# Six extra dense products per round of the banded attention of a decoder trunk

## The chip, the core and the metric

The kernel runs on one core of one Trainium2 chip. The metric is the device time of one execution in microseconds, smaller is better, as the median of several runs. TensorE is called PE here, VectorE DVE, ScalarE ACT, GpSimd POOL and SyncE SP.

PE's clock has two levels, 1.2 and 2.4 GHz. The profile's windows print the granted clock as a share: 0.50 is 1.2 GHz, 1.00 is 2.4 GHz, and anything between is a stretch in which it changed.

## The reference

One inference step of two decoder layers over a prompt of 512 tokens and eight sequences of eight new tokens, all in float32. Layer 0 has a latent attention, layer 1 a banded one; behind each stands a mixer that gathers single experts. The change touches only the banded attention over the prompt:

```
def sink_attention(q, k, v, mask, sinks):
    s = jnp.einsum('nqkgd,nskd->nkgqs', q, k).astype(jnp.float32) * SWA_SCALE
    s = jnp.where(mask[:, None, None], s, NEG_INF)
    ...
    p = jax.nn.softmax(jnp.concatenate([s, sink], axis=-1), axis=-1)[..., :-1]
    return jnp.einsum('nkgqs,nskd->nqkgd', p.astype(v.dtype), v)
```

There are 16 query heads of 64 columns in 4 groups, and each group shares one key head and one value head. A block of 128 queries sees its own 128 keys and the 128 before them.

## The kernel before

The program is a row of blocks, one behind the other: setup, modulation, latent attention (with `mla_prompt`), the mixer of layer 0, then layer 1 with `swa_project`, `swa_prompt`, `swa_sample` and `project_out`, then the mixer of layer 1 and the last norm. All engines meet at the end of a block, so a block that takes longer moves everything behind it.

`swa_prompt` (from L1001) is the block of the change. It goes through four rounds, one for each key head, in a hardware loop on each engine. A round begins with its preparation:

- POOL copies the round's queries and keys out of `qkv` into `qs` and `ks` (L1014, L1015). It may do so as soon as PE has turned those of the round before, since `S_ps` is raised by PE's last transpose.
- PE turns them with 20 transposes against the identity (`pe_prep`, L1017): 4 of the keys into bank 0 (L1020) and 16 of the queries into banks 1 to 4 (L1023). A transpose is called a turn below.
- ACT copies the five banks into SBUF, as `kT` (L1031) and four parts of `qT` (L1033), and raises `S_rd`. These are the turned copies.
- PE waits for `S_rd` (`ready`, L1026) before the first scores.

Then the generic `attend` (L535) runs 16 units (4 query heads times 4 blocks of 128 queries). For each unit PE makes the scores (L593: 64 rows of contraction, 128 or 256 columns out, in one of the banks 2 to 4). DVE adds the mask, takes the maximum and makes the bias (L640 to L644), and ACT takes the exponentials (L624, L625). PE turns the probabilities (L611, into bank 5 or 6), DVE copies them out (L660), and PE multiplies them with the values (L600, into bank 7). DVE scales the result into `o_tok` (L650 to L652). PE asks for scores two units ahead of the values. Every engine works through its own list in order, and semaphores alone tie the lists together. A float32 product of the program is two MATMUL instructions in the trace, a transpose one.

Of the kernel before, what the change touches and what calls it, by code (L numbers as in the profile page):

```python
# [89 lines left out]
def wait_apart(eng, sem, value, settled):  # L90


    if isinstance(value, int):
        eng.wait_ge(sem, value)
        return
    value = eng.to_reg(value)
    eng.wait_ge(*settled)
    eng.wait_ge(sem, value)
# [776 lines left out]
def swa(nc, a, o, scratch, sbuf, sem, bank, x, ident, mod, stat, rstd, junk, tiles):  # L875

    s = ExitStack()
    o_tok = sbuf(s, "o_tok1", [P, NT, D])
    qkv = sbuf(s, "qkv", [P, NT, SWA_N])
    swa_project(nc, a, o, sbuf, sem, bank, x, ident, mod, stat, rstd, junk, tiles, qkv)  # L880
    swa_prompt(nc, a, sbuf, sem, bank, ident, qkv, o_tok)
    swa_sample(nc, a, o, scratch, sbuf, sem, bank, ident, qkv, o_tok)
    project_out(nc, a["swa_w_o"][0], "so_", sbuf, sem, bank, x, ident, mod, junk, NT, o_tok)
    s.close()
# [116 lines left out]
def swa_prompt(nc, a, sbuf, sem, bank, ident, qkv, o_tok):  # L1001

    s = ExitStack()
    qs = sbuf(s, "wt_qs", [P, NTP, GRP * HD])
    ks = sbuf(s, "wt_ks", [P, NTP, HD])
    qT = sbuf(s, "wt_qT", [HD, GRP, SEQ])
    kT = sbuf(s, "wt_kT", [HD, SEQ])
    band = sbuf(s, "wt_band", [P, 2 * P])
    sinks = sbuf(s, "wt_sinks", [P, H])
    S_in, S_cp, S_ps, S_rd = [sem("wt_" + n) for n in "mask_in copied qk_ps qk_ready".split()]  # L1010

    def pool_prep(pool, i, odd):
        pool.wait_ge(S_ps, i + START)
        nc.gpsimd.tensor_copy(qs[:], qkv[:, 0:NTP, bass.ds(i * GRP * HD, GRP * HD)])  # L1014
        nc.gpsimd.tensor_copy(ks[:], qkv[:, 0:NTP, bass.ds(i * HD + H * HD, HD)]).then_inc(S_cp, 1)  # L1015

    def pe_prep(pe, i, odd):  # L1017
        wait_apart(pe, S_cp, i + 1, (S_in, 32))
        for t in range(NTP):
            pe.transpose(bank[0][0:HD, t * P:(t + 1) * P], ks[:, t, :], ident[:])  # L1020
        for j in range(GRP):
            for t in range(NTP):
                last = pe.transpose(bank[1 + j][0:HD, t * P:(t + 1) * P], qs[:, t, j * HD:(j + 1) * HD], ident[:])  # L1023
        last.then_inc(S_ps, 1)

    def ready(pe, i):  # L1026
        wait_apart(pe, S_rd, i + 1, (S_in, 32))

    def act_prep(act, i, odd):
        act.wait_ge(S_ps, i + 1 + START)  # L1030
        nc.scalar.copy(kT[:], bank[0][0:HD, :])  # L1031
        for j in range(GRP):
            last = nc.scalar.copy(qT[:, j, :], bank[1 + j][0:HD, :])  # L1033
        last.then_inc(S_rd, 1)

    units = []
    for j in range(GRP):
        for n in range(NTP):
            k0 = max(n - 1, 0)
            m = band[:] if n else band[:, P:2 * P]  # L1040
            units.append(dict(j=j, t=n, q=qT[:, j, n * P:(n + 1) * P], k=kT[:, k0 * P:(n + 1) * P], n=(n + 1 - k0) * P,
                              masks=[(slice(0, (n + 1 - k0) * P), m)], keys=list(range(k0, n + 1))))
    pool_body, pe_body, act_body, dve_body = attend(
        nc, sbuf, sem, bank, s, "wt_", KVH, units, SWA_SCALE,
        dict(pool=pool_prep, pe=pe_prep, act=act_prep, ready=ready, sets=1, ident=ident[:], settled=(S_in, 32)),
        v_of=lambda i, u, kt: qkv[:, kt, bass.ds(i * HD + (H + KVH) * HD, HD)],
        out_of=lambda i, u: o_tok[:, units[u]["t"], bass.ds(i * GRP * HD + units[u]["j"] * HD, HD)],
        sink_of=lambda i, u: sinks[:, bass.ds(i * GRP + units[u]["j"], 1)])
    with nc.Block() as block:
        @block.sync  # L1050
        def _(sp):
            sp.dma_start(band[:], a["k_band"]).then_inc(S_in, 16)
            sp.dma_start(sinks[:], a["swa_sinks"][0:1, :].to_broadcast([P, H])).then_inc(S_in, 16)

        @block.gpsimd
        def _(pool):
            pool.sem_inc(S_ps, START)  # L1057
            pool_body(pool)

        @block.tensor  # L1060
        def _(pe):
            pe_body(pe)

        @block.scalar
        def _(act):
            act_body(act)

        @block.vector
        def _(dve):
            dve.wait_ge(S_in, 32)  # L1070
            dve_body(dve)
    s.close()
# [1022 lines left out]
```

## Time and profile before

| | |
|---|---|
| median of 3 runs | 4888.44 us (4885.94 to 4889.21) |
| the profiled execution | 4889.44 us |
| its span | 4887.6 us |
| PE busy over the span | 3840.0 us (79%) |
| DVE busy over the span | 2591.2 us (53%) |
| `swa_prompt`, first turn to last product of values | 2768.3 to 2959.0 us of the span |
| mean granted PE clock over the span | 0.866 |

The times in the trace are microseconds from the start of the span. A line of the timeline is one instruction or several like ones merged: start, length, engine, line, operation, what is written from what is read, count, and in brackets how long the engine had been idle before it and what ended that. A line of the windows gives for each engine the busy time in a stretch and the number of instructions in it, then PE's clock and the DMA queues' share and rate.

### The profile page before, as it was taken

The page shows a single profiled execution, that of the slowest core. Times are in us where ns is not written, and L with a number is a line of the kernel's source. Part 1 is how long each engine was busy: PE and PEld are TensorE (multiplying, and loading weights), DVE is VectorE, ACT ScalarE, POOL GpSimd, SP SyncE. Part 2 cuts the span into 40 slices and gives each one's busy share as a digit, 9 for nine tenths or more (in the row PEclk, how much of TensorE's full clock was granted, in tenths as well). Part 3 has the DMA queues.
Part 4 walks back from the last instruction along what each step waited for, and adds up shares of the span by engine and source line. Part 5 has one row for each costly group of instructions (what it writes and reads, how often), then busy time and mean ns, then how long its engine had stood idle before and what let it go on. Part 6 is the DMA issues. An engine that isn't in the chain of part 4 may idle for free. (4 is left out here: it accounts for less than half of the span.)

```text
span 4887.6 us, 41715 instructions
## 1 busy us (share of the span) xinstructions
PE 3840.0 (79%) x11081; PEld 1862.1 (38%) x11081; DVE 2591.2 (53%) x6419; ACT 978.4 (20%) x2613; POOL 2446.2 (50%) x2407
## 2 busy tenths in 40 slices
PE   3378886899999999778776886694777787788776
PEld 0144543454444554334222454362333333333322
DVE  1115437666666666447541363277666656656643
ACT  0012211333333343111110131111111111111111
POOL 0010000777777777676770000003777777777774
PEclk8689888999999999889888755897988888888898
DMA  9500012999999999999993001124999999999997
GB/s 345 187 6 0 35 52 58 384 394 380 397 384 379 384 391 374 365 386 351 363 408 141 5 0 58 38 62 186 409 409 409 409 406 409 406 409 409 400 409 305
DMA packets 509378, 1381.48 MB, mean 283 GB/s; under 512 B 84466, under 2 KB 176691, under 8 KB 508276
## 3 DMA queue, kind: packets, MB, share of 16 engines
q0 software_dynamic: 331776, 1208.11, 63.1%
q1 hardware_dynamic: 176996, 170.89, 10.9%
q8 instruction: 75, 1.23, 0.1%
q14 instruction: 99, 0.81, 0.0%
q10 hardware_dynamic: 432, 0.44, 0.0%
HBM read 1374.86 MB, written 6.09 MB: 283 GB/s over the span
## 5 line engine op out<-in xcount | busy, mean ns | idle before, releaser
L1896 PE MATMUL bank<-px_rows,px_d 128*128 128x512 f32 (+1 forms) x2304 | 1319.6, 657 | 510.4 <-DMA px_rows<-in_peer_v,px_experts 499.6
L1557 POOL DMA_INDIRECT px_rows<-in_peer_u,px_experts x1152 | 1210.1, 1050 | 762.3 <-DVE px_experts L1635 402.0
L1557 POOL DMA_INDIRECT px_rows<-in_peer_v,px_experts x1152 | 1184.3, 1028 | 446.0 <-issue 277.7
L1897 PE MATMUL bank<-px_rows,px_d 128*128 128x512 f32 (+1 forms) x2304 | 1266.8, 633 | 0.0
L1591 DVE SCALAR_TENSOR_TENSOR px_rows<-px_rows,bank 128x1024 f32<-128x1024 f32 x576 | 700.9, 1221 | 580.1 <-DMA px_rows<-in_peer_u,px_experts 562.5
L1591 DVE SCALAR_TENSOR_TENSOR px_rows<-px_rows,h 128x1024 f32<-128x1024 f32 x576 | 690.5, 1223 | 293.2 <-DMA px_rows<-in_peer_u,px_experts 286.7
L1896 PEld LDWEIGHTS bank<-px_rows,px_d 128*128 128x128 f32 (+1 forms) x2304 | 434.5, 201 | 1077.9 <-issue 991.0
L1897 PEld LDWEIGHTS bank<-px_rows,px_d 128*128 128x128 f32 (+1 forms) x2304 | 459.3, 199 | 643.6 <-issue 643.6
L1789 ACT ACTIVATE px_d<-ident,px_coef 128x128 f32<-128x128 f32 x1024 | 342.5, 391 | 898.1 <-DVE px_coef L1601 875.5
L1387 PE MATMUL bank<-pk_hT,pk_w 128*128 128x512 f32 x512 | 230.2, 603 | 0.0
L1672 DVE TENSOR_REDUCE px_ntop<-bank 128x1 f32<-128x512 f32 (+1 forms) x72 | 46.0, 639 | 276.2 <-PE bank L1919 275.9
L1781 ACT ACTIVATE px_gelus<-px_dots 128x8 f32<-128x8 f32 x144 | 30.1, 209 | 583.2 <-DVE px_rows L1591 582.7
L1387 PEld LDWEIGHTS bank<-pk_hT,pk_w 128*128 128x128 f32 x512 | 97.0, 195 | 110.7 <-issue 110.7
L271 PE MATMUL bank<-mr_w,cT 128*9 128x512 f32 x384 | 55.4, 741 | 96.8 <-DMA mr_w<-in_w_mod 96.8
L1014 POOL COPY wt_qs<-qkv 128x1024 f32 x4 | 4.2, 1039 | 241.7 <-POOLq L1057 143.4
L1928 PE MATMUL bank<-px_room 128*128 128x256 f32 x512 | 121.1, 379 | 0.0
L1928 PEld LDWEIGHTS bank<-px_room 128*128 128x128 f32 x512 | 97.4, 190 | 41.4 <-issue 31.5
L994 PE MATMUL bank<-sp_w,sp_hT 128*128 128x512 f32 x240 | 106.7, 605 | 5.9 <-DVE qkv L961 5.1
L1908 PE MATMUL bank<-ident,px_room 128*128 128x128 f32 x512 | 90.2, 278 | 24.3 <-DMA px_room<-in_cache_mla_kpe 24.3
L1305 POOL TENSOR_TENSOR pk_rms_inv<-pk_squares,stat 128x4 f32<-128x4 f32 (+1 forms) x2 | 0.4, 196 | 217.3 <-ACT junk L1316 217.3
L1818 ACT COPY px_room<-bank 128x512 f32<-128x512 f32 (+1 forms) x72 | 39.6, 550 | 293.2 <-PE bank L1936 262.6
L421 POOL MEMSET rstd<- 128x4 f32 x1 | 0.1, 101 | 194.1 <-POOLq L305 194.1
(354 smaller groups left out, 4093.3 us busy)
## 6 DMA issues: line engine op xcount, KB each, us to landing
mr_w<-in_w_mod SPq DMA_DIRECT2D x24, 2048.0 KB, 20.0
px_room<-in_cache_mla_ckv SPq DMA_DIRECT2D x256, 128.0 KB
px_rows<-in_peer_u,px_experts POOLq DMA_INDIRECT x1152, 10.1
px_rows<-in_peer_v,px_experts POOLq DMA_INDIRECT x1152, 10.4
pk_w<-in_peer_w_q SPq DMA_DIRECT2D x32, 512.0 KB, 3.7
px_room<-in_peer_w_q SPq DMA_DIRECT2D x16, 512.0 KB, 11.2
mod_prompt<-mod_rows SPq DMA_DIRECT2D x4, 1536.0 KB, 6.1
sp_w<-in_swa_w_qkv SPq DMA_DIRECT2D x1, 6144.0 KB, 19.1
```

The costliest lines, as they stand in the source:

```text
L271: last = pe.matmul(bank[STRIPS * (r % 2) + j][strip(j), :], cT[:, c, :], w[r % 2][j][:, c, :], start=(c == 0), stop=(c == DC - 1))
L994: last = pe.matmul(bank[2 + n][:], hT[:, c, :], w[:, c, n * 512:(n + 1) * 512], start=(c == 0), stop=(c == DC - 1))
L1387: last = pe.matmul(wide[:], w[p][:, c, :], hT[:, c, 0:SEQ], start=(c == 0), stop=(c == DC - 1))
L1557: pool.indirect_dma_start(row_buf[n % RING][:], None, table, offset(ap=experts[:, slot:slot + 1], axis=0)).then_inc(landed[n % RING], 16)
L1591: nc.vector.scalar_tensor_tensor(out=u[:], in0=u[:], scalar=1.0, in1=h, op0=ALU.mult, op1=ALU.mult, accum_out=dots[:, slot % KEEP:slot % K ...
L1672: kd.step(nc.vector.tensor_reduce(ntop[:, b % 2, g:g + 1], src, AX_X, ALU.max, negate=True))
L1789: nc.scalar.activation(diag[slot % RD][:, 0:shape.shape[1]], shape[:], ACT.Copy, scale=coef[:, slot % KEEP:slot % KEEP + 1]).then_inc(S_d, 1)
L1818: nc.scalar.copy(probsT[0:r, 0:cols], bank[6][0:r, 0:cols]).then_inc(S_pt, 1)
L1896: pe.matmul(bank[0][0:m, :], d[:, 0:m], v[:, 0:512], start=first, stop=last)
L1897: pe.matmul(bank[1][0:m, :], d[:, 0:m], v[:, 512:D], start=first, stop=last).then_inc(S_vf, 1)
L1908: pe.transpose(bank[2 + c][:, j * P:(j + 1) * P], page[:, j, c * P:(c + 1) * P], ident[:])
L1928: last = pe.matmul(bank[7][:, 0:KL], probsT[:, j * P:(j + 1) * P], page[:, j, 0:KL], start=(j == 0), stop=(j == GP - 1))
```

## The change

Behind the 20 turns, and ahead of the wait for the turned copies, PE gets six more products in each round. Each has the 128x128 identity and 512 columns of `qkv` as operands (which of the two is loaded as weights, the rows below say), and writes the whole of bank 5. Nothing reads that result: bank 5 is next written by the turn of the first unit's probabilities.

```
         for j in range(GRP):
             for t in range(NTP):
                 last = pe.transpose(bank[1 + j][0:HD, t * P:(t + 1) * P], qs[:, t, j * HD:(j + 1) * HD], ident[:])
         last.then_inc(S_ps, 1)
+
+        for _ in range(6):
+            pe.matmul(bank[5][:], ident[:], qkv[:, 0, 0:512], start=True, stop=True)
```

The products stand behind the instruction that raises `S_ps`, so POOL and ACT are released by the same turn as before. On PE's list, at the head of a round (bank is PSUM, wt_ks and wt_qs the copies to be turned, wt_kT and wt_qT the turned copies), before:

```order
L563 ISA
L1020 MATMUL bank<-ident,wt_ks 64x128 x4
L1023 MATMUL bank<-ident,wt_qs 64x128 x16
L593 MATMUL bank<-wt_kT,wt_qT 128x128
L593 MATMUL bank<-wt_kT,wt_qT 128x256 x2
L609 ISA
L611 MATMUL bank<-ident,wt_probs 128x128
```

and at the same place of the changed program:

```order
L563 ISA
L1020 MATMUL bank<-ident,wt_ks 64x128 x4
L1023 MATMUL bank<-ident,wt_qs 64x128 x16
L1027 MATMUL bank<-qkv,ident 128x512 x6
L593 MATMUL bank<-wt_kT,wt_qT 128x128
L593 MATMUL bank<-wt_kT,wt_qT 128x256 x2
L609 ISA
```

The six stand between the last turn and the first scores; nothing else has moved. The identity is the weight and `qkv` the moving operand.

## Rows read from the trace of the kernel before

**Rows 1.** The page's headline.

```profile
span 4887.6 us, 41715 instructions
```

**Rows 2.** Windows of rounds 1, 2, 4: stretch, length, busy by engine, PEclk, DMA.

```profile
2768.30:2772.80 4.50, 4.48 (x20) 3.37 (x20) 0.07 (x1) 0.00 (x0) 0.00 (x0) 0.50 0.00 0
2772.80:2776.20 3.40, 0.71 (x4) 0.70 (x5) 0.22 (x1) 2.51 (x5) 1.39 (x2) 0.99 0.00 0
...
2820.80:2824.00 3.20, 0.78 (x5) 0.76 (x6) 0.29 (x1) 2.27 (x5) 1.28 (x2) 1.00 0.00 0
...
2911.00:2917.20 6.20, 4.48 (x21) 3.37 (x21) 0.61 (x3) 1.69 (x4) 0.00 (x0) 0.50 0.00 0
2917.20:2958.60 41.40, 36.97 (x116) 24.98 (x116) 30.73 (x125) 12.36 (x50) 0.00 (x0) 0.50 0.00 0
```

**Rows 3.** Timeline of PE: heads and ends of rounds 1, 2 and 4.

```profile
2768.32 1.06 PE L1020 MATMUL bank<-ident,wt_ks 128*64 128x128 f32 x4 [14.73 <-DMA wt_sinks<-in_swa_sinks]
2769.18 3.62 PE L1023 MATMUL bank<-ident,wt_qs 128*64 128x128 f32 x16
2775.49 1.72 PE L593 MATMUL bank<-wt_kT,wt_qT 64*128 64x128 f32 x6 [2.69 <-ACT wt_qT L1033]
...
2815.17 1.09 PE L600 MATMUL bank<-qkv,wt_probsT 128*128 x4 [0.93 <-issue]
...
2823.22 1.66 PE L593 MATMUL bank<-wt_kT,wt_qT 64*128 64x128 f32 x6 [2.69 <-ACT wt_qT L1033]
...
2862.64 1.09 PE L600 MATMUL bank<-qkv,wt_probsT 128*128 x4 [0.93 <-issue]
...
2918.17 2.47 PE L593 MATMUL bank<-wt_kT,wt_qT 64*128 64x128 f32 x6 [2.69 <-ACT wt_qT L1033]
...
2957.91 1.09 PE L600 MATMUL bank<-qkv,wt_probsT 128*128 x4 [0.93 <-issue]
```

**Rows 4.** Timeline of ACT, head of round 1.

```profile
2773.32 2.03 ACT L1033 COPY wt_qT<-bank 64x512 f32<-64x512 f32 x4
```

**Rows 5.** Timeline of DVE: first mask of rounds 2 and 4, a later one of round 2.

```profile
2823.71 0.30 DVE L640 TENSOR_TENSOR bank<-bank,wt_band 128x128 f32<-128x128 f32 x1 [6.62 <-PE bank L593]
...
2832.27 0.43 DVE L640 TENSOR_TENSOR bank<-bank,wt_band 128x256 f32<-128x256 f32 x1 [0.26 <-PE bank L593]
...
2918.97 0.30 DVE L640 TENSOR_TENSOR bank<-bank,wt_band 128x128 f32<-128x128 f32 x1 [6.94 <-PE bank L593]
```

**Rows 6.** DVE's waits, 2760 to 2959 us: total us, times, longest.

```profile
DVE bank L640 <- PE bank L593: 32.8, 28, 7.6
...
DVE wt_total L650 <- PE bank L600: 10.8, 11, 1.2
```

**Rows 7.** Timeline of PE: unbroken runs in other blocks.

```profile
360.07 3.44 PE L728 MATMUL bank<-wuv,ckvT 128*128 128x512 f32 x4 [4.26 <-PEq L400]
...
586.05 6.46 PE L838 MATMUL bank<-ident,o_tok 128*128 128x128 f32 x32 [2.84 <-PEq L759]
...
2737.55 16.04 PE L994 MATMUL bank<-sp_w,sp_hT 128*128 128x512 f32 x37
```

**Rows 8.** Windows in the latent attention and in project_out of layer 0.

```profile
360.00:363.00 3.00, 2.93 (x4) 1.41 (x5) 0.07 (x1) 0.00 (x0) 1.34 (x3) 0.50 0.07 22
363.00:370.00 7.00, 7.00 (x17) 3.13 (x17) 0.00 (x0) 2.34 (x4) 0.00 (x0) 1.00 0.00 0
585.80:591.60 5.80, 5.55 (x26) 5.58 (x27) 0.00 (x0) 3.09 (x6) 0.00 (x0) 0.50 0.78 263
591.60:595.00 3.40, 1.86 (x11) 1.18 (x10) 0.00 (x0) 1.50 (x3) 0.00 (x0) 0.98 1.05 390
...
380.00:570.00 190.00, 150.90 (x728) 95.87 (x728) 108.73 (x383) 52.30 (x158) 10.40 (x28) 0.91 0.00 0
...
520.10:523.40 3.30, 2.21 (x20) 1.90 (x18) 1.96 (x6) 0.08 (x1) 0.00 (x0) 1.00 0.00 0
523.60:526.80 3.20, 3.20 (x11) 2.26 (x11) 1.95 (x8) 0.46 (x2) 0.00 (x0) 0.50 0.00 0
```

More of the change, by code:

```diff
@@ L1024, in pe_prep @@
         last.then_inc(S_ps, 1)
+        for _ in range(6):
+            pe.matmul(bank[5][:], ident[:], qkv[:, 0, 0:512], start=True, stop=True)
     def ready(pe, i):
```

## The prediction

> **What bounds the kernel now.** The change sits in one block, so I read that block alone, and only in the end set it against the whole span [rows 1]. First the windows: the banded attention runs its 190 us almost wholly at a clock of 0.50. Round 1 turns for 4.5 us at 0.50, then stands at 0.99 for 3.4 us, in which PE has little to do [rows 2]; rounds 2 and 3 repeat it. In round 4 the clock does not rise at all [rows 2]. Next the timeline of PE, for what stands where the six products go. From the first turn to the first scores it is 2775.49 - 2768.32 = 7.17 us: 20 turns, then 2.69 us idle until ACT has copied the last part of qT [rows 3]; ACT copies without a break up to 2775.35 [rows 4]. The 2.69 us are the same in all four rounds. That gap is the only free cover which the products have.
>
> Third, which engine sets the pace behind the head. PE looks busy (36.97 of 41.40 us in round 4 [rows 2]), but at half clock. DVE waits for scores 32.8 us in 28 waits, and the four waits at the heads are nearly all of it: 7.6 [rows 6], 6.62 (twice) and 6.94 [rows 5]; 5.0 us are left for the 24 inside the rounds [rows 6]. In round 2 DVE's first wait for scores comes at 2832.27, 9 us behind the first scores, and is 0.26 us long [rows 5]. So DVE's chain of mask, maximum, bias and copies is the bound inside a round, with PE close behind, and only at the end of a round does PE hold DVE up visibly, by about 1 us three times (10.8 us in 11 waits, the twelfth lies past the window) [rows 6]. A faster PE has little to give here.
>
> **The change part by part.** Six float32 products are 12 MATMULs of 128x512. Their price at full clock: 37 like ones take 16.04 us [rows 7], 0.43 each, so 12 x 0.43 = 5.16 us. At half clock four take 3.44 us [rows 7], 0.86 each, so 10.3 us. They follow the last turn at once. The identity and qkv have long been there, and bank 5 is free, since PE itself waited for DVE's last copy out of it in the round before. Both prices are over 2.69 us, so the products always end behind the copies, and the wait for qT is gone in every round. What is late instead is the first scores, and DVE behind them; nothing can be done ahead, as DVE waits for just these.
>
> How late depends on when the clock rises. At half clock the turns take 4.3 us (four begin 2769.18 - 2768.32 = 0.86 us apart [rows 3], 0.215 each, times 20) and the products 10.3, 14.6 together. If the clock doubles x us after the first turn, the scores come (14.6 + x)/2 us behind that turn, against 7.17 before. In the trace the clock rose 4.5 us behind the first turn in round 1 [rows 2]. Other unbroken runs bound it: behind 2.9 us in the products that begin at 360.07, behind 5.6 us in the turns that begin at 586.05 [rows 7, 8]. With x = 2.9 the scores are 1.6 us late, with 5.6 2.9 us. Round 4 is no exception to be feared: its turns ended and PE went idle before the clock had risen, and now PE goes on working. I take x = 4.1, a little under the middle, because in rounds 2 to 4 PE is not idle ahead of the turns either: (14.6 + 4.1)/2 - 7.17 = 2.2 us, four times 8.7 us (ends 6.3 and 11.7). The rounds will not fall on the clock's rises as they did, so I use one value for all.
>
> One rule speaks against this. The rows show the clock rising behind nothing but turns (20 of them, 4.48 us busy, then 0.99 [rows 2]). The Trainium skill, page "TensorE: Matmul & The Clock Gate", section "Part 4: PE-mode transpose", says that full clock "doesn't engage" for transposes, which do not count as PE being busy in the same way. By that rule the products would begin at half clock and the change would cost about twice as much; the trace disagrees, and the sum stays with the trace. What it would give is the first rival below.
>
> What comes back: the scores now start with the clock up. Rounds 2 and 3 have that already, for about 1 us. From the first scores to the last product of values round 2 takes 2862.64 - 2823.22 = 39.42 us, round 1 39.68 and round 4 39.74 [rows 3]; in round 4 DVE gets its first scores 0.80 us behind their start, in round 2 0.49 [rows 5]. If all four run like round 2, 0.26 + 0.32 = 0.6 us come back. A longer stretch at full clock brings hardly more: DVE has no wait for scores to save in the first 9 us [rows 5]. So between 0 and 0.6 us; I take 0.6, as the clock stood for 3.4 us even behind the turns alone, with PE idle [rows 2].
>
> Does the clock hold for the rest of the round? In the latent attention, which runs through the same code, it is 0.91 in the mean [rows 8]. But there dense products of 128x512 stand inside the rounds, and where they do not come it falls: from 520.10 to 523.40 PE is busy 2.21 of 3.30 us at full clock with the same turns and products of values, and the next stretch is at 0.50 [rows 8]. The banded rounds are thinner still, 64 rows of contraction for scores against 96. I expect it to fall some microseconds behind the first scores, so the end of each round and the next turns run at half clock as now.
>
> POOL's copies for the next round and ACT's wait hang on the last turn, which comes no later. No DMA is added, and SP has nothing in this stretch. The blocks behind start later by the sum and are otherwise as before; PE's clock there is 0.50 at their start in both kernels.
>
> **The sum:** +8.7 - 0.6 = +8.1 us on the profiled 4889.44 us (span 4887.6 [rows 1], the rest lies around it), 4897.5. That execution is 1.0 us over the median of the three runs, so the median goes to 4888.44 + 8.1 = 4896.5 us, 0.17% more. A measurement of this kernel tells about 0.2%, 9.8 us, from no change: my forecast is on the near side of that line, not far from it.
>
> **The rivals.** *The turns do not raise the clock for the products*, so that only the products' own run does (slower). They begin at half clock, and the clock doubles 2.9 to 5.6 us into them, as at 360.07 and 586.05 [rows 7, 8]: (10.3 + 4.25)/2 = 7.3 us behind 4.3 us of turns, 4.4 us late in each round, 17.6 - 0.6 = +17 us, 4905.5. It decides from the moment that the granted clock is still 0.50 when the third product begins. Against it stand three heads in which turns alone raised it, for it round 4, where they did not. This is the case that the skill's rule would make. Its far end is a clock that never rises in the head: 14.6 - 7.17 = 7.4 us four times, +30 us, 4918. The run at 360.07 speaks against that, as 128x512 products raised the clock there.
>
> *The clock stays up through the rounds* (faster). Then the head takes 14.6/2 = 7.3 us, 0.1 later than now, the 5.0 us of DVE's waits for scores go, and of each of the 12 waits at the ends, in which four products of values take 1.09 us [rows 3], about half of that goes, 6.5 us in all. +0.5 - 5.0 - 6.5 - 0.6 = -11.6 us, 4877. It decides if the windows in the middle of the rounds show 1.00. The latent attention speaks for it, the fall at 523.40 against it.
>
> *It holds for a part*, some 10 to 20 us into a round: each scores wait inside is about 0.2 us, so the sum goes down by 1 to 3 us and ends at 4893 to 4895.5, still no change.
>
> **How the numbers follow.** The forecast (rise in or just behind the turns, fall early in the round) 0.78, spread from 4894 to 4900.5 by x and by what comes back, with 0.22 of it past the line at 4898.2. Rise late 0.06, never 0.03, clock held 0.06, held for a part 0.07. Slower by over 0.2%: 0.22 + 0.06 + 0.03 = 0.31. Faster: most of 0.06, 0.05. Within 0.2%: the rest, 0.64. The range takes in the forecast with the scatter of the runs (4885.94 to 4889.21 before) and the case held for a part: 4890 to 4903. Rise late, never and full hold lie outside, 0.15, and the rest is what such scatter may put beyond.
>
> **What would show it.** In the profile of the changed kernel the wait of the first scores for ACT is gone in all four rounds; 12 new MATMULs stand at the head of each, 0.43 us apart from the third or so on; the first scores come 8.7 to 10.1 us behind the first turn; DVE's four head waits grow by about 2.2 us each, from 27.8 to some 36 us; the clock is 1.00 over most of the products and back at 0.50 for the larger part of the round; the block is 8 us longer and nothing else differs. I am wrong if the clock is 1.00 in mid-round (then faster), or if products stand 0.86 us apart for half of the run (then slower).

## The result and the profile after

The changed kernel takes 4900.02 us in the median of 9 runs (4894.65 to 4906.23), the kernel before 4888.44 us (9 runs, 4877.86 to 4893.65). The ratio is 1.0028 with an interval of 1.0018 to 1.0038: slower by 0.28%, some 9 to 19 us. The prediction said 4896.5 us, within 4890 to 4903, and gave most of its chance to "within 0.2%"; the time lies in the range, past that line.

The block tells where it went. The timeline of PE, heads of rounds 1 and 3 and the last product of values, answers to [rows 3]:

```profile
2775.35 1.06 PE L1020 MATMUL bank<-ident,wt_ks 128*64 128x128 f32 x4 [14.74 <-DMA wt_sinks<-in_swa_sinks]
2776.21 3.62 PE L1023 MATMUL bank<-ident,wt_qs 128*64 128x128 f32 x16
2779.62 5.54 PE L1027 MATMUL bank<-qkv,ident 128*128 128x512 f32 x12
2785.09 1.35 PE L593 MATMUL bank<-wt_kT,wt_qT 64*128 64x128 f32 x6
...
2876.20 1.06 PE L1020 MATMUL bank<-ident,wt_ks 128*64 128x128 f32 x4
2877.05 2.89 PE L1023 MATMUL bank<-ident,wt_qs 128*64 128x128 f32 x16
2879.78 5.32 PE L1027 MATMUL bank<-qkv,ident 128*128 128x512 f32 x12
2885.02 1.35 PE L593 MATMUL bank<-wt_kT,wt_qT 64*128 64x128 f32 x6
...
2974.67 1.09 PE L600 MATMUL bank<-qkv,wt_probsT 128*128 x4 [0.92 <-issue]
```

The bracket behind the first scores, 2.69 us until ACT had copied qT, is gone in all four rounds. The scores now follow the products without a pause: 2785.09 - 2775.35 = 9.74 us behind the first turn in round 1, 8.82 in round 3, against 7.17 before. Rounds 2 and 4 start theirs at 2835.85 and 2935.18, 10.17 and 9.82 us behind their first turns at 2825.68 and 2925.36 (not shown). From the first turn to the last product of values it is 2974.67 - 2775.35 = 199.32 us; before it was 2957.91 - 2768.32 = 189.59 [rows 3]. The block is 9.73 us longer.

The clock, in windows of round 1 (turns; products; the rest until it falls; the rest of the round) and of round 3 (turns until it rises; the rest of the head; the round behind its fall), answers to [rows 2]. Columns: stretch, length, busy time and instructions of PE, weight load, DVE, ACT and POOL, PE's clock, DMA share, GB/s:

```profile
2775.35:2779.90 4.55, 4.55 (x21) 3.87 (x22) 0.07 (x1) 0.03 (x1) 0.00 (x0) 0.50 0.00 0
2780.20:2784.90 4.70, 4.70 (x12) 1.90 (x10) 0.00 (x0) 2.18 (x5) 1.19 (x2) 1.00 0.00 0
2785.00:2790.20 5.20, 2.99 (x14) 1.69 (x13) 3.89 (x15) 1.92 (x8) 0.00 (x0) 1.00 0.01 2
2790.40:2825.60 35.20, 31.93 (x104) 22.07 (x104) 26.62 (x111) 10.68 (x41) 0.00 (x0) 0.50 0.00 1
2876.20:2879.00 2.80, 2.80 (x15) 2.33 (x16) 0.61 (x3) 0.00 (x0) 0.00 (x0) 0.50 0.00 0
2879.20:2885.00 5.80, 5.80 (x19) 2.68 (x17) 0.00 (x0) 2.51 (x5) 1.38 (x2) 1.00 0.00 0
2889.40:2925.30 35.90, 32.50 (x105) 22.57 (x106) 27.29 (x113) 11.39 (x43) 0.00 (x0) 0.50 0.00 0
```

The clock rose behind the turns in round 1 and in the middle of them in round 3, stood over most of the products and some 5 us of the units, and was back at 0.50 for the last 35 us of each round. (In rounds 2 and 4, not shown, it rose 1.3 and 0.6 us into the products.)

DVE's waits over the whole block, answering to [rows 6] (total us, times, longest):

```profile
DVE bank L640 <- PE bank L593: 42.5, 28, 10.2
...
DVE wt_total L650 <- PE bank L600: 12.1, 12, 1.2
```

The same 28 waits for scores are 42.5 us against 32.8, 9.7 us more; that is the whole of the block's lengthening. The twelve waits at the ends of the rounds still last about 1 us each; with the twelfth, which lies past the window of [rows 6], they came to 12.1 us before the change too.

The profiled executions differ by more than the block: the spans are 4903.3 and 4887.6 us. 7.0 us of that lie ahead of the block (first turn at 2775.35 against 2768.32), where the two programs are the same. Such scatter is also in the runs of one kernel, 4877.86 to 4893.65 us before, and in the profiled executions of the experiments below the same first turn comes between 2762.0 and 2776.0. The block's 9.7 us lie inside the measured 9 to 19; nothing in the profile asks for more.

### The profile page after: what moved, and what is told of

The parts are those of the page before. It is cut to its first block and busy times, and to the rows that moved or that the text cites. A ratio compares the mean times of both kernels' runs of the same rounds, so it can differ in the third digit from the quotient of the medians.

```text
span 4903.3 us, 41811 instructions
## 1 busy us (share of the span) xinstructions
PE 3845.2 (78%) x11129; PEld 1867.7 (38%) x11129; DVE 2592.1 (53%) x6419; ACT 977.4 (20%) x2613; POOL 2438.9 (50%) x2407
## 5 line engine op out<-in xcount | busy, mean ns | idle before, releaser
L1560 POOL DMA_INDIRECT px_rows<-in_peer_u,px_experts x1152 | 1196.9, 1039 | 764.4 <-DVE px_experts L1638 401.0
```

What stands on the lines that cost most here:

```text
L1560: pool.indirect_dma_start(row_buf[n % RING][:], None, table, offset(ap=experts[:, slot:slot + 1], axis=0)).then_inc(landed[n % RING], 16)
```

## The experiments

All are timed against the kernel before on the same chip. Their ratio is that of the kernel named to the kernel before.

**Is the late start of the scores the whole price?** Two kernels change the number of products alone.

```
-        for _ in range(6):
+        for _ in range(3):
```

> Three products per round instead of six. Theory (only what ends behind the turned copies costs): turns and products are 4.3 + 5.2 = 9.4 us at half clock, so the first scores come (9.4 + x)/2 = 6.2 to 7.5 us behind the first turn for a clock that rises x = 2.9 to 5.6 us behind it, against 7.17 for the copies; the copies end last in nearly every round, the cost is 0 to 1 us in all and the time that of the kernel before (ratio 0.9995 to 1.0003). Rival (something besides the late scores costs, such as the longer loop or the reading of qkv): about half of the change's +11.6 us is left, some +6 us.

Measured: 4890.32 us against 4890.40, ratio 1.0004 (0.9995 to 1.0012): no change. The head of round 4 in its timeline:

```profile
2910.71 1.06 PE L1020 MATMUL bank<-ident,wt_ks 128*64 128x128 f32 x4
2911.56 3.62 PE L1023 MATMUL bank<-ident,wt_qs 128*64 128x128 f32 x16
2914.98 3.08 PE L1027 MATMUL bank<-qkv,ident 128*128 128x512 f32 x6
2917.98 1.35 PE L593 MATMUL bank<-wt_kT,wt_qT 64*128 64x128 f32 x6
```

The first scores come 7.27 us behind the first turn, 0.1 more than before, and in the other rounds 6.99 to 7.17. The block, counted to the first turn of the next one, takes 192.8 us against 193.3 before. Three products fit under ACT's copies and cost nothing, though these rounds carry extra instructions and read qkv as well. The rival of a second price falls by the block; the timing alone, which allows 5.9 us, only just excludes its 6.

```
-        for _ in range(6):
+        for _ in range(12):
```

> Twelve products per round instead of six. Theory: (4.3 + 20.6 + x)/2 with x near 4.5 is 14.7 us from the first turn to the first scores, 7.5 us later than in the kernel before, four times 30 us, and the clock is back at 0.50 some 5 us behind the first scores as with six. Rival (a longer dense run holds the clock for the rest of the round): the gains of a held clock, 5 us of waits for scores and 6.5 at the ends of the rounds, come off, and it is only some 18 us slower.

Measured: 4923.48 us, ratio 1.0071 (1.0058 to 1.0084), 28 to 41 us slower. The scores come 14.1 to 14.2 us behind the first turn, 7.0 later than before, in all four rounds; the theory had 7.5 for each. Round 4 in windows, behind the clock's rise and behind its fall:

```profile
2929.50:2943.00 13.50, 12.28 (x36) 5.78 (x34) 1.91 (x7) 3.15 (x8) 0.00 (x0) 1.00 0.00 0
2943.20:2980.00 36.80, 33.72 (x107) 22.74 (x107) 28.60 (x118) 10.88 (x45) 0.00 (x0) 0.50 0.00 0
```

Twice the run of dense products does not hold the clock any longer: the scores start at 2940.27, and it falls 2.8 us later. So three, six and twelve products cost 0, 9.7 and 28 us in the block (the last is four times 7.0), which is just what they stand out behind the copies.

**What would a held clock be worth, and what holds it?** The last five put products into the units, where the change has none; they are called fillers below. They write bank 0, which nothing reads between ACT's copies and the next turns. `sink` is set for the banded attention alone, and `moving` is qkv. First 256 columns, with no products at the head:

```
                 if u:
                     values(u - 1)
+                if sink:
+                    pe.matmul(bank[0][:, 0:256], prep["ident"], prep["moving"][:, 0, 0:256], start=True, stop=True)
```

> No products at the head; instead one product of 256 columns behind each of the units 1 to 15 of a round, into bank 0, which nothing reads then. Theory (the clock fell in mid-round because PE had too little to do at full clock): it now stays at 1.00 through the rounds and mostly through the next turns; DVE's 5 us of waits for scores inside the rounds go, its waits for values at the ends halve (5 to 6.5 us), and turns at full clock bring the first scores up to 2.1 us earlier in rounds 2 to 4, 12 to 18 us faster in all, ratio 0.9964 to 0.9976. Rival (DVE sets the pace whatever the clock, and the products only fill PE's list): no change, or slower by the 15 x 4 x 0.2 us that they take at full clock.

The edit does not quite do what was expected of it: it stands outside the condition, so the first unit has a filler too, and the trace has 128 MATMULs of them, two for each of 64 units.

Measured: 4928.35 us, ratio 1.0086 (1.0071 to 1.0101). Both theory and rival fell, as both took full clock for granted. Round 1 in windows, from the first scores to the clock's fall and from there on:

```profile
2770.40:2771.50 1.10, 1.08 (x6) 0.88 (x6) 0.55 (x2) 0.00 (x0) 0.00 (x0) 1.00 0.00 0
2771.80:2820.00 48.20, 46.84 (x138) 30.16 (x138) 30.17 (x122) 12.81 (x49) 0.00 (x0) 0.50 0.00 1
```

The clock fell at the head as ever, where the units had hardly begun. From there PE was busy 46.84 of 48.20 us at half clock and became the bound, and the clock did not come back before the next head. In the timeline a unit shows what that costs:

```profile
2780.34 1.22 PE L593 MATMUL bank<-wt_kT,wt_qT 64*128 64x256 f32 x2
2781.49 0.69 PE L611 MATMUL bank<-ident,wt_probs 128*128 128x128 f32 x2
2781.97 0.95 PE L600 MATMUL bank<-qkv,wt_probsT 128*128 x4
2782.72 1.17 PE L616 MATMUL bank<-qkv,ident 128*128 128x256 f32 x2
2783.82 1.22 PE L593 MATMUL bank<-wt_kT,wt_qT 64*128 64x256 f32 x2
```

2783.82 - 2780.34 = 3.48 us a unit, where PE has no pause. Only the heads showed what the theory meant: in rounds 2 to 4 the clock rose between 0.6 us ahead of the first turn and 1.4 us behind it, stood over the wait for ACT, and the first scores came 5.0 to 5.7 us behind the first turn.

```
+        for _ in range(3):
+            pe.matmul(bank[5][:], ident[:], qkv[:, 0, 0:512], start=True, stop=True)
```

added to that kernel at the head:

> As the run with products in the units, and three products of 512 columns at the head of each round besides. Theory: turns at full clock take 2.2 us and three products 2.6, which end with the copies at about 5.0 us behind the first turn, so they cost nothing and keep the clock up over the head: 5.0 against 7.17 us in all rounds but the first, 15 to 20 us faster in all. Rival (the clock survives the 2.7 us gap at the head by itself): the same time as with products in the units alone, within 2 us.

Measured: 4921.85 us, ratio 1.0068 (1.0053 to 1.0082). The theory fell: the clock went down behind the first units here too, and from 2780 to 2818 us PE was busy 37.83 of 38 us at 0.50. The rival is nearer. The block, counted to the first turn of the next one, takes 229.6 us against 230.0 without the three products, and the heads of rounds 2 to 4 take 5.1 to 6.0 us, no less than there; the medians lie 6.5 us apart, with intervals that overlap. In these two runs fillers of 256 columns did not hold the clock, and they made PE the bound once it had fallen.

Then fillers of 512 columns, in the same place, with the six products of the change at the head:

```
                 if u:
                     values(u - 1)
+                if sink:
+                    pe.matmul(bank[0][:, 0:512], prep["ident"], prep["moving"][:, 0, 0:512], start=True, stop=True)
```

> The six products at the head as in the change, and one product of the full 512 columns behind each unit of a round, the first and the last included (with 256 columns and none behind the first unit the clock fell at the head and never came back, and PE at half clock set the pace). Theory (more work in every unit keeps the clock up, and at full clock PE, with 0.86 us more a unit, stays below DVE's 2.3 us): the clock is 1.00 through the rounds, the first scores come 7.3 us behind the first turn, DVE's waits inside the rounds go and the ends shorten, 8 to 12 us faster than the kernel before. Rival (the clock falls behind the head all the same): a unit costs PE over 3.5 us at half clock, 60 us slower or more.

(The run with 256 columns did have a filler behind the first unit, so that part of the reason does not stand.)

Measured: 4897.82 us, ratio 1.0016 (1.0005 to 1.0027), with runs from 4891.24 to 4915.60; neither the gain of the theory nor the price of the rival. The windows of the profiled execution, of 4902.98 us, tell both stories, round 1, the head of round 2, the rest of round 2 in two parts:

```profile
2763.00:2811.00 48.00, 45.22 (x177) 24.17 (x178) 30.70 (x126) 15.33 (x54) 1.39 (x2) 0.95 0.00 1
2811.50:2822.20 10.70, 9.39 (x41) 5.56 (x41) 2.91 (x12) 3.23 (x9) 1.39 (x2) 1.00 0.00 0
2822.40:2863.20 40.80, 40.80 (x93) 20.01 (x92) 20.60 (x84) 8.37 (x36) 0.00 (x0) 0.50 0.00 0
2863.40:2875.00 11.60, 10.71 (x48) 5.91 (x47) 8.01 (x33) 3.52 (x10) 0.00 (x0) 1.00 0.00 0
```

Where the clock held, the theory holds: the last product of values (counted to the fourth of its four instructions) starts 38.3 to 38.5 us behind the first scores in rounds 1 and 3, against 40.1 to 40.4 in the kernel before. Where it fell, 3 us behind the first scores of round 2, PE was without a pause for 41 us and the round took 55.6 us behind its scores instead. It fell in round 4 as well, 2.8 us behind the first scores, but was back after 13.7 us, and that round took 44.1. Six products at the head did not keep it from falling.

With three at the head instead of six:

```
-        for _ in range(6):
+        for _ in range(3):
```

> As the run with six products and 512 columns in the units, but three products at the head. Theory (clock held): turns at full clock and three products end with the copies at 5.0 us behind the first turn, 15 to 20 us faster than the kernel before. Rival (three are too few to carry the clock over to the units): the clock falls at the head in some rounds, which then take 10 us longer or more; slower than the kernel before.

Measured: 4876.49 us against 4891.78, ratio 0.9967 (0.9955 to 0.9979): faster, as the theory said. Rounds 2 to 4 have their first scores 5.06 us behind the first turn, and the clock held but for one stretch of 6.8 us. The profiled execution is the slowest of the six, 4887.16 us; how often the clock fell in the others is not known. Windows of round 2, of the head of round 4 and of that stretch:

```profile
2822.00:2865.90 43.90, 40.94 (x174) 21.87 (x174) 31.47 (x129) 15.32 (x54) 1.39 (x2) 1.00 0.00 0
2909.80:2917.30 7.50, 6.27 (x32) 4.06 (x32) 2.12 (x8) 3.09 (x8) 0.00 (x0) 1.00 0.00 0
2917.50:2924.10 6.60, 6.60 (x13) 2.76 (x13) 3.71 (x15) 2.24 (x9) 0.00 (x0) 0.50 0.00 0
```

It fell 2.5 us behind the first scores of round 4 (2914.87), near the place at which it fell in the run with six. PE waits there 1.2 us for the first exponentials. It waits as long in the rounds in which the clock held, so the wait alone does not decide.

This run differs from the one with 256 columns and three at the head in the columns of the fillers alone, and it is the clearest pair of the set: 0.9967 against 1.0068, one fall that was soon over against a fall in each round. Why six at the head did worse than three is only in part known: with the clock up the heads of rounds 2 to 4 take 7.46 us against 5.06, and the rest lies in the falls, whose cause no run shows.

So the last one fills that wait:

```
                     scores(u + 2)
+                if sink and u == 0:
+                    pe.matmul(bank[0][:], prep["ident"], prep["moving"][:, 0, 0:512], start=True, stop=True)
                 pe.wait_ge(S_pr, i * U + u + 1)
```

> As the run with three products at the head and one of 512 columns behind each unit, and one more of 512 columns behind the first three scores of a round, in the 1.2 us in which PE waits for the first exponentials (in the runs with 512 columns the clock fell there, 2.5 to 3.3 us behind the first scores, in two rounds of four and in one of four). Theory (that wait is the one weak place): the clock is 1.00 from the first products to the end of the block, every round but the first takes 5.06 us to the first scores and 38.3 to 38.5 behind them, the block is 12 to 13 us shorter than in the kernel before (193.3 us), and the time 13 to 17 us under it. Rival (the fall comes from something else, such as where the round stands against the chip's own timing): the clock falls in some round all the same, and that round takes 3 us more or, if it does not come back, 15.

Measured: 4876.37 us against 4886.93, ratio 0.9978 (0.9969 to 0.9987). The clock over the block, and the head of round 3 in its timeline (L610 is the new product, L618 the fillers):

```profile
2780.00:2960.00 180.00, 166.96 (x695) 87.36 (x693) 127.75 (x517) 59.83 (x215) 7.70 (x12) 0.99 0.01 4
```

```profile
2865.16 0.63 PE L1024 MATMUL bank<-ident,wt_ks 128*64 128x128 f32 x4 [0.25 <-issue]
2865.62 1.91 PE L1027 MATMUL bank<-ident,wt_qs 128*64 128x128 f32 x16
2867.37 2.74 PE L1031 MATMUL bank<-qkv,ident 128*128 128x512 f32 x6
2870.22 1.32 PE L593 MATMUL bank<-wt_kT,wt_qT 64*128 64x128 f32 x6
2871.47 1.12 PE L610 MATMUL bank<-qkv,ident 128*128 128x512 f32 x2
2872.77 0.33 PE L613 MATMUL bank<-ident,wt_probs 128*128 128x128 f32 x1 [0.17 <-ACT wt_probs L629]
```

The clock never fell from 2779.6 to 2957.1, in this one execution. The block, counted to the first turn of the next one, is 179.9 us against 193.3, 13.4 shorter, a little over the theory's 12 to 13. The measured time is 6 to 15 us under the kernel before, 10.6 by the medians, where the theory had 13 to 17. Whether this is better than the run ahead of it can't be told: their intervals overlap. So that filling the wait is what kept the clock up is argued from one profile of each, not shown. DVE's waits show where the gain lies:

```profile
DVE bank L644 <- PE bank L593: 24.6, 16, 7.5
...
DVE wt_total L654 <- PE bank L600: 4.8, 8, 0.8
```

The four waits at the heads are 7.50, 4.79, 4.98 and 4.98 us of the 24.6, 22.3 against 27.8 before; 2.3 us are left inside the rounds, against 5.0, and those at the ends fall from 12.1 us to 4.8.

## Why the prediction was right, and where it was off

*The gap of 2.69 us is the only cover, and the products end behind it.* Right: the wait for ACT is gone in all four rounds, three products fit and are free, six and twelve cost what stands out.

*The head takes (14.6 + x)/2 us.* Right to 0.1 us in each round. The clock rose about 4.7 us behind the first turn in round 1, which gives 9.65 against 9.74; in round 3 2.8, which gives 8.7 against 8.82.

*x = 4.1 and 8.7 us for four heads.* Too low: the four delays are 2.57, 3.00, 1.65 and 2.65 us, 9.87 in all. The rounds did fall on different places of the clock's rises, from 2.8 to 5.6 us, but three of the four stood late. That is 1.2 us of the miss. The reason for taking x under the middle, that PE is not idle ahead of the turns in rounds 2 to 4, is not borne out: rounds 2 and 4 rose 5.6 and 4.9 us behind their first turns, later than round 1.

*0.6 us come back from scores that start at full clock.* Wrong by most of it. Round 4 gave 0.26 us, from 40.41 to 40.15 between the first scores and the last product of values (to the fourth of its four instructions, as above). The 0.26 us of round 1 did not come: DVE stops at the same place of round 1 in the changed kernel too, with the clock at 1.00,

```profile
2789.42 0.15 DVE L644 TENSOR_SCALAR wt_bias<-wt_top 128x1 f32<-128x1 f32 x1 [0.26 <-DVE wt_top L643]
```

so it is a matter of the first round and not of PE; I had put it down to the clock from the round's length alone. The other three rounds lost 0.03 to 0.04 us each, so 0.2 us came back. The block thus came to +9.7 where the sum had +8.1, and with the scatter of the runs the median to +11.6. The chance for "slower by over 0.2%" was 0.31: the forecast stood close to that line and the case fell on its other side.

*Transposes raise the clock.* Right: in round 3 of the changed kernel it rose with only turns behind it in that round, 0.7 us ahead of the first product. In the other three heads it rose 0.4 to 1.3 us into the products, where the first rival, with its time near 4905, had 2.9 to 5.6. The Trainium skill, page "TensorE: Matmul & The Clock Gate", section "Part 4: PE-mode transpose", says that full clock does not engage for transposes. Round 3 does not bear it out: the granted clock went from 0.50 to 1.00 at 2879.05, and the first product starts at 2879.78.

*The clock falls early in the round.* Right: some 5 us behind the first scores with six products, 3 with twelve.

*A clock held through the rounds is worth 11.6 us.* This price of a rival is not borne out to its size. It had 12.1 us behind the heads: 5.0 from the waits inside the rounds, 6.5 from their ends and 0.6 from the start. In the run that held the clock the block was 13.4 us shorter, but 6.4 of that lie in the heads, which turned at full clock and had three products instead of six; behind the heads it was 7.0. In the two rounds of the run with six products that held it, first scores to last values took 1.8 us less than before, or 7.2 for four. All these runs carry fillers, whose own time is in the numbers, so what a held clock is worth without them stays open.

## What to carry to other kernels

Extra products are free up to the length of the gap that they stand in and cost all that stands out of it, so measure that gap at the clock which they will run at; here three fit and six did not. A burst ahead of a thin stretch did not keep PE at full clock through it: six or twelve products bought 3 to 5 us of the units. In this block whole rounds at full clock were seen only with products of 512 columns inside the stretch, and not in every round. Where such fillers do not hold the clock they do harm, since at half clock they take double the time and can make PE the bound, as with 256 columns here.

## What the runs showed of the hardware that I had not expected

A PE that is busy by the profile is not always at full clock. In the run with six products and fillers of 512 columns PE was busy for 40.80 of 40.80 us at 0.50 in round 2, with the same instructions that held 1.00 in round 1. In round 4 the clock fell in the same place and was back after 13.7 us, and in the run with three products after 6.8 us. So the busy share of the profile did not tell how long the clock would stay down; what did, the weight loads between the products, the 64 rows of the scores or something else, no run here tells apart.
